# Eleven dummy products instead of two ahead of the first pair of experts

**Profile.** How to read it: one execution, slowest core, us unless ns; L and a number is a source line. 1 busy time by engine, 2 the same in 40 slices (tenths; PEclk the granted TensorE clock), 3 DMA queues, 4 the chain that set the end, 5 groups by cost and what they waited for, 6 DMA issues and landing times.

```text
span 1335.1 us, 14771 instructions
## 1 busy us (share of the span) xinstructions
PE 1271.5 (95%) x5986; PEld 681.6 (51%) x5986; DVE 569.1 (43%) x1261; ACT 271.4 (20%) x556; POOL 117.3 (9%) x124
## 2 busy tenths in 40 slices
PE   7999989999999999899989999999999999989995
PEld 5777653444444444343678888634444444434432
DVE  5486341443343433342566662424343344333334
ACT  3257611011101110000442221110111011110003
POOL 3850010000000000000000000100000000000001
PEclk8999989999999999899999999899999999999998
DMA  9301978999999999999523339779999999999992
GB/s 340 108 1 40 424 303 342 428 426 427 426 426 427 427 426 426 428 426 424 146 90 103 105 142 393 303 311 428 427 426 425 428 426 426 425 427 426 428 425 119
DMA packets 66331, 450.74 MB, mean 338 GB/s; under 512 B 17722, under 2 KB 33108, under 8 KB 40660
## 3 DMA queue, kind: packets, MB, share of 16 engines
q1 hardware_dynamic: 60000, 436.09, 79.0%
q0 software_dynamic: 5760, 12.59, 2.5%
q10 hardware_dynamic: 500, 1.06, 0.2%
HBM read 451.79 MB, written 6.32 MB: 343 GB/s over the span
## 4 chain that ended last, share of the span: by engine, by line
PE 74%; DMA 20%; DVE 3%; ACT 2%; issue 1%; SPq 0%; POOLq 0%; DVEq 0%; ACTq 0%
PE ps L1180 26%; PE ps L967 20%; PE ps L1205 12%; PE ps L1172 7%; DMA big<-in_moe_w_gate_up_dram 7%; DMA xr<-in_moe_w_gate_up_dram 6%; DMA small<-in_moe_w_gate_up_dram 6%; PE ps L1153 2%; PE ps L1109 1%; PE ps L925 1%; DMA arena<-h_rows,arena 1%; PE ps L1048 1%; PE ps L1198 1%; PE ps L1015 1%; PE ps L1166 1%; PE ps L1035 1%
## 5 line engine op out<-in xcount | busy, mean ns | idle before, releaser
L1180 PE MATMUL ps<-big,arena 128*64 128x512 f32 x784 | 301.2, 605 | 8.7 <-DMA small<-in_moe_w_gate_up_dram 5.5
L1180 PE MATMUL ps<-arena 128*64 128x512 f32 x528 | 214.5, 613 | 4.0 <-DMA big<-in_moe_w_gate_up_dram 3.7
L1180 PE MATMUL ps<-small,arena 128*64 128x512 f32 x368 | 162.3, 604 | 3.4 <-DMA big<-in_moe_w_gate_up_dram 3.4
L1180 PEld LDWEIGHTS ps<-big,arena 128*64 128x64 f32 x784 | 92.2, 139 | 123.7 <-issue 123.7
L1797 DVE TENSOR_TENSOR h<-ps,h 128x512 f32<-128x512 f32 x240 | 149.0, 683 | 11.2 <-PE ps L1172 11.2
L1172 PE MATMUL ps<-arena_parts 128*128 128x512 f32 x512 | 135.0, 406 | 1.7 <-DVE arena_parts L1757 1.7
L1205 PE MATMUL ps<-big,arena 128*64 128x512 f32 x336 | 134.5, 595 | 0.0
L814 ACT ACTIVATE gain<-ps,slot_root 128x512 f32<-128x512 f32 x32 | 37.0, 1158 | 449.4 <-PE ps L1180 449.3
L1205 PE MATMUL ps<-arena 128*64 128x512 f32 x320 | 127.5, 595 | 0.0
L1757 DVE SCALAR_TENSOR_TENSOR arena_parts<-ps,slot_gate,arena_parts 128x512 fp32r<-128x512 f32 x64 | 48.0, 751 | 172.6 <-ACT arena_parts L828 172.6
L1172 PEld LDWEIGHTS ps<-arena_parts 128*128 128x128 f32 x512 | 91.2, 188 | 52.4 <-issue 35.0
(11 more groups left out here) (213 smaller groups left out, 1648.7 us busy)
## 6 DMA issues: line engine op xcount, KB each, us to landing
big<-in_moe_w_gate_up_dram SPq DMA_DIRECT2D x49, 2048.0 KB, 29.5
arena<-in_moe_w_gate_up_dram SPq DMA_DIRECT2D x33, 2048.0 KB, 29.1
small<-in_moe_w_gate_up_dram SPq DMA_DIRECT2D x23, 2048.0 KB, 26.6
big<-in_moe_w_down_dram SPq DMA_DIRECT2D x21, 2048.0 KB, 28.8
arena<-in_moe_w_down_dram SPq DMA_DIRECT2D x20, 2048.0 KB, 32.1
xr<-in_moe_w_gate_up_dram SPq DMA_DIRECT2D x12, 2048.0 KB, 29.4
small<-in_moe_w_down_dram SPq DMA_DIRECT2D x11, 2048.0 KB, 31.9
xt<-in_moe_w_gate_up_dram SPq DMA_DIRECT2D x11, 2048.0 KB, 27.3
```

The lines of the kernel that those rows point to most:

```text
L1180: mm = nc.tensor.matmul(ps[2 + half][j * BLOCK:(j + 1) * BLOCK, :], xg[:, k, j * BLOCK:(j + 1) * BLOCK], ws[j][:, k % per, half * FF:(half ...
```

**Old kernel.**

| | before |
|---|---|
| median of 3 executions | 1334.35 us (1331.84 to 1336.56) |
| the profiled execution, its time | 1337.05 us |
| the profiled execution, its span | 1335.1 us |
| TensorE (PE) busy | 1271.5 us, 95% |
| VectorE (DVE) busy | 569.1 us, 43% |
| ScalarE (ACT) busy | 271.4 us, 20% |
| mean rate of DMA | 338 GB/s |
| chain that ended last | PE 74%, DMA 20%, DVE 3%, ACT 2% |
| mean granted clock of TensorE | 0.976 of full speed |

**Reference program.**

```python
D_MODEL = 1024; SEQ = 512; DEPTH = 2
N_EXPERTS = 32; TOP_K_IN_GROUP = 2; EXPERT_FF = 512

def hierarchical_moe(h, w_group, b_group, w_expert, b_expert, w_gate_up, w_down):
    ...                                   # each token picks two of the 32 experts
    xs = x_pad[slot_tok].reshape(n_blk, MOE_BLOCK, D)
    def expert_block(args):
        xb, e = args
        g, u = jnp.split(xb @ w_gate_up[e], 2, axis=-1)
        return (jax.nn.silu(g) * u) @ w_down[e]
    ys = lax.map(expert_block, (xs, blk_expert)).reshape(capacity, D)
    out = jax.ops.segment_sum(ys * slot_gate[:, None].astype(ys.dtype), slot_tok, num_segments=T + 1)[:T]
```

**Change tried.** The number of dummy products between the last `index` and the wait for the gathered rows goes from 2 to 11, in both layers.

```diff
@@ -1226,7 +1226,7 @@
                 index(S, GATE, TAB)
                 pe.wait_ge(S.selected, o + 2)
                 index(S)
-                keep_busy(2, 3)
+                keep_busy(11, 3)
                 pe.wait_ge(S.picked_in, 16 * (o + 1))
                 turn_picked(S, 0)
```

**Outcome.** Run time went up by 0.86%.

The kernel with eleven dummies takes 1346.43 us, the median of 4 executions (1344.5 to 1347.45), against 1334.13 us before (1331.84 to 1336.56). The ratio is 1.0086, with a 95% interval from 1.0072 to 1.01, so 11.5 us slower, between 9.6 and 13.3. (The medians differ by 12.3 us; the ratio weighs all executions.) The profiled execution took 1347.0 us, its span is 1345.1 us.

What follows compares the result with a forecast made beforehand. Weights (DMA at 1.01 of its share) bound a layer's bulk, but at its start the ring waits for the first gate and up products. First releases 3.0 and 5.4 us later sum to 8.4 us slower, about 1342.5 us, range 1338 to 1346.5.

Steps and rivals of the forecast that it cites:

- the layer pays a delay of its start in full: Start of each layer: delaying the first gate and up products moves the remaining weight stream and layer's end by its own length.
- one dummy costs some 0.86 us at full clock: Dummies at each layer's start: some 0.86 us for one at full clock, so eleven cost 9.4 us.
- the clock still falls and comes back while the dummies run: Dummies at each layer's start: clock falls, returns after about 3.3 us of dense dummies, which adds 1.6 us.
- What is given back: After the dummies: turning takes 1.0 us instead of 1.97, first gate and up quarter 3.5 instead of 5.6 and 4.4.
- The first layer's delay: First layer's first release of a ring place: from about 204.6 to 207.6 us, 3.0 us later.
- The second layer, forecast at 5.4 us: Second layer's first release of a ring place: from 874.9 to 880.3 us, 5.4 us later.
- The other ways that were named: Alternative outcomes for the whole kernel: about 1333 us, 1339.5 us without the 1.6 us per layer, or 1346 us.
- A clock that stays at full: Layer starts: dense dummies keep the clock at full and later stretches gain clock too; then about 1333 us.
- a stream that catches up in some gap: Weight stream after the layer's start: catches up the delay in a gap the forecast doesn't see; then about 1333 us.
- A clock that comes back one step later in both layers: Dummies at both layers' starts: the clock returns one step later than expected; then 1346 us.

**Why the prediction was right on the whole and too small by 4 us.**

Forecast were 1342.5 us, a range of 1338 to 1346.5, and slower with a chance of 0.87; measured were 1346.43 us against 1334.13, a ratio of 1.0086 (1.0072 to 1.01). The medians differ by 12.3 us (11.5 by the ratio), where 8.4 were forecast. The time lies inside the range by 0.07 us, and two of its four executions (1347.0 and 1347.45) lie above: that it fell inside is in part luck.

**The main cause.** The weights are loaded into a ring of 11 places, and a place is loaded again only once the products that read it are done. With eleven dummies TensorE is still in them when the first pair's gathered rows land (at 199.5 us; the dummies end at 205.9), and until its first gate and up products are done no place comes free, so the DMA engines stand still. From 199 to 205 us of the first layer the trace shows TensorE 100% busy with dummies and next to nothing moved. From the first dummy to the first reload of a ring place it takes 16.9 us instead of 12.4 in the first layer and 16.3 instead of 10.2 in the second (means of the profiled executions): 10.6 us. The rest of the layer is a weight stream at 426 to 427 GB/s, at 1.01 of the DMA share, in both kernels, and it doesn't catch up: from the first reload to the second layer's dummies it takes 659.7 us before and 659.3 after. Nine extra dummies in each layer, put ahead of the ninth pair and not ahead of the first, cost nothing that shows (ratio 0.9993, 0.9981 to 1.0006): so it is the delay of the first reload that costs, not the work on TensorE, though that is 95% busy.

**Step by step.**

- That the layer pays a delay of its start in full: right. With nine dummies more in each layer, twenty in all, the kernel took 1364.12 us, some 17 us above eleven, where their own time is 15.4 us; the first reload moved by 8.2 and 7.7 us more.
- That one dummy costs some 0.86 us at full clock, and that the clock still falls and comes back while the dummies run: right. Granted 0.59 within 195 to 196 us and 1.00 from 199 us on, the eleven took 11.39 and 11.38 us; forecast were 11.0 and 11.1. From eleven to twenty the second layer's dummies grew from 11.38 to 19.11 us, which is 0.86 us for each. The monitor of TensorE's clock in the Trainium skill (page "TensorE: Matmul & The Clock Gate", section "Part 1: The HAM clock gate") gates the engine to half clock after an idle stretch and frees it under steady work. Both are seen here: TensorE was idle from 193 to 194 us, the clock fell within 195 to 196, and it came back under the dummies.
- What is given back (the turning and the first quarter at 2.4 GHz instead of 1.2): right in kind. The turning took 1.06 us instead of 1.97. The first quarter started 1.3 and 1.2 us after the dummies and took 3.7 us to the first reload, where 1.2 and 3.5 us were forecast. With five dummies, which end some 2.1 us after the rows land, the two effects cancel: 1336.01 against 1335.11 us (1.0009, 0.9997 to 1.0021).
- The first layer's delay, the term that was mis-sized: forecast at 3.0 us. With eleven dummies in the first layer alone the kernel took 1341.55 us, 6.4 us more than before (4.3 to 8.7). One part is the clock. The forecast took the way from the first dummy to the first reload from one execution of the kernel before, where the clock was low from 193 to 203 us and the way took 13.05 us, and put it at 15.8 us with eleven. In another execution of the same stretch with two dummies the clock fell only within 196 to 197 us, and the way took 11.36 us. With eleven it took 16.38 us, and 17.41 where the clock had fallen before the dummies began (granted 0.50 from 192 to 193 us). Taken over all, the delay there is 4.5 us, not 3.0. The other part is not in the forecast at all and has no known cause: in the executions with eleven dummies the first dummy itself starts 1.8 us later on the mean (193.5 against 191.7 us), in code that the change doesn't touch. With it the first reload is 6.3 us later. Two executions against three can't say whether that is chance. The same section of the Trainium skill says that the monitor runs free of the kernel's start, so that one kernel meets it in another phase from run to run. The traces agree: the same code has a stretch at half clock between 58 and 62 us in the profiled execution with eleven dummies and none in the one before.
- The second layer, forecast at 5.4 us: with eleven dummies there alone it was 5.2 us (3.3 to 6.9) by the timed executions. By the traces it was 6.1 us from the first dummy to the first reload, and 5.4 us from the first layer's first reload to the second layer's. Right.
- The other ways that were named. A clock that stays at full (1333 us) didn't come: in each of the executions with eleven dummies the clock still fell. Nor did a stream that catches up in some gap: windows of 40 us show 425 to 428 GB/s in both kernels from 260 to 620 and from 940 to 1260 us. A clock that comes back one step later in both layers would have given 1346 us, which is nearly the measured time, but it isn't what happened in the profiled execution: its dummies took 11.39 and 11.38 us, 0.4 and 0.3 more than forecast.

The ways from first dummy to first reload account for 10.6 of the 11.5 us that the ratio makes, and the positions of the two reloads for 11.7; both lie within the interval.

**What to carry to other kernels.**

Dummies that keep the clock up are free here as long as what they run past the landing of the awaited data is no more than what the faster clock gives back: five, which ended some 2.1 us past it, cost nothing that shows. Past that each one is paid in full, if what follows releases the stream that bounds the kernel (nine more cost 17 us over the two layers, against 15.4 of their own time). The same dummies in mid-stream, where transfers are queued, cost nothing that shows. Take the gain of a faster clock from several executions, since one profile holds one phase of the clock.

**What had not been expected.**

- With two dummies, the same code between the first dummy and the first reload varies by 1.7 us in one layer (11.36 to 13.05 us), nearly all of it by the place where the clock falls (the first gate and up products took 9.25 and 7.66 us). That is over a tenth of a per cent of the whole, in one stretch.
- 8.0 us of pure extra work in each layer, on an engine that is 95% busy, can't be seen in the time (1335.6 against 1334.96 us, with nine dummies added ahead of the ninth pair): TensorE's waits for weights in the first layer shrank from 9.6 to 3.7 us.
- The gather of the second layer landed 9.0 us after its issue in the execution with eleven dummies and 6.2 us in the one before. It ended within 876 to 877 us, still 4.4 us ahead of the turning, so it cost nothing there.
